# Delta-rule inversion: the transposed inverse turned from the updated one, and the narrow rows turned two tiles later

**Trace summary.** How to read it: one execution, slowest core, us unless ns; L and a number is a source line. 1 busy time by engine, 2 the same in 40 slices (tenths; PEclk the granted TensorE clock), 3 DMA queues, 4 the chain that set the end, 5 groups by cost and what they waited for, 6 DMA issues and landing times. The chain is left out here.

```text
span 5379.0 us, 61794 instructions
## 1 busy us (share of the span) xinstructions
PE 5036.6 (94%) x23862; PEld 4037.5 (75%) x23862; DVE 3028.1 (56%) x5431; ACT 1726.1 (32%) x2636; POOL 704.4 (13%) x493
## 2 busy tenths in 40 slices
PE   8778899999999999988899998999998999989998
PEld 6237678888878888877877686788778876767787
DVE  6577568899204444475555466544565555565433
ACT  3314333333322222232233323333322333323421
POOL 3741002222340000002200001100012000011000
PEclk9789999999999999989999998999989999989999
DMA  2012133555546555520022120222200221212222
GB/s 102 24 47 86 48 108 115 182 182 184 187 149 220 196 192 192 195 83 1 17 83 79 40 90 32 102 97 95 84 31 1 80 71 54 75 40 102 90 97 71
DMA packets 231730, 527.55 MB, mean 98 GB/s; under 512 B 19600, under 2 KB 89488, under 8 KB 230032
## 3 DMA queue, kind: packets, MB, share of 16 engines
q1 hardware_dynamic: 231440, 523.61, 28.8%
HBM read 448.03 MB, written 75.50 MB: 97 GB/s over the span
## 5 line engine op out<-in xcount | busy, mean ns | idle before, releaser
L408 DVE TENSOR_TENSOR weight_low<-ring,weight_high 128x1024 fp32r<-128x1024 f32 (+2 forms) x607 | 711.8, 1173 | 1269.5 <-PE banks L104 1204.1
L396 ACT CAST weight_high<-ring 128x1024 fp32r<-128x1024 f32 (+2 forms) x728 | 729.6, 1004 | 573.2 <-PE banks L104 552.4
L102 PE MATMUL banks<-x_high,weight_high 128*128 128x512 f32 x1856 | 752.9, 406 | 50.4 <-DVE x_low L461 22.9
L104 PE MATMUL banks<-x_high,weight_low 128*128 128x512 f32 x1856 | 732.9, 395 | 0.0
L103 PE MATMUL banks<-x_low,weight_high 128*128 128x512 f32 x1856 | 732.6, 395 | 0.0
L408 POOL TENSOR_TENSOR weight_low<-ring,weight_high 128x1024 fp32r<-128x1024 f32 (+1 forms) x121 | 300.0, 2481 | 2610.3 <-PEq L59 1621.6
L102 PEld LDWEIGHTS banks<-x_high,weight_high 128*128 128x128 f32 x1856 | 355.1, 191 | 163.9 <-issue 76.2
L103 PEld LDWEIGHTS banks<-x_low,weight_high 128*128 128x128 f32 x1856 | 354.8, 191 | 76.5 <-issue 5.8
L102 PE MATMUL banks<-xn_high,weight_high 128*128 128x512 f32 x1024 | 411.0, 401 | 0.7 <-ACT hT L1549 0.7
L104 PEld LDWEIGHTS banks<-x_high,weight_low 128*128 128x128 f32 x1856 | 354.0, 191 | 76.4
L102 PE MATMUL banks<-act_high,weight_high 128*128 128x512 f32 x1024 | 399.3, 390 | 11.1 <-DVE act_low L1760 11.1
(11 more groups left out here) (606 smaller groups left out, 9387.3 us busy)
## 6 DMA issues: line engine op xcount, KB each, us to landing
ring<-in_peer_u SPq DMA_DIRECT2D x128, 512.0 KB, 3.4
ring<-in_peer_v SPq DMA_DIRECT2D x128, 512.0 KB, 3.3
acts<-dot_act SPq DMA_DIRECT2D x128, 256.0 KB, 2.0
gates<-gate_block SPq DMA_DIRECT2D x64, 512.0 KB, 6.0
activations<-acts SPq DMA_DIRECT2D x128, 256.0 KB, 3.6
gates_in<-gates SPq DMA_DIRECT2D x128, 256.0 KB, 3.8
ring<-in_w_up SPq DMA_DIRECT2D x64, 512.0 KB, 3.3
ring<-in_w_down SPq DMA_DIRECT2D x64, 512.0 KB, 3.3
```

Source lines behind the costliest of these rows:

```text
L102: nc.tensor.matmul(out, w_high, x_high, start=start, stop=False)
L104: return nc.tensor.matmul(out, w_low, x_high, start=False, stop=stop)
L396: self.nc.scalar.copy(self.wH[:, g % HIGHS, 0:kc * P], self.ring[:, g % SLOTS, 0:kc * P]).then_inc(self.high_made, 1)
L408: ops.tensor_tensor(self.wL[:, g % LOWS, 0:kc * P], self.ring[:, g % SLOTS, 0:kc * P], self.wH[:, g % HIGHS, 0:kc * P].bitcast(F32), ALU.s ...
```

**Starting point.**

| | us |
|---|---|
| median of 3 runs | 5384.28 (5381.77 to 5384.46) |
| the profiled execution's own time | 5380.81 |
| its span | 5379.0 |
| TensorE matmul (PE) busy | 5036.6 (94%) |
| VectorE (DVE) busy | 3028.1 (56%) |
| ScalarE (ACT) busy | 1726.1 (32%) |
| GpSimd (POOL) busy | 704.4 (13%) |

**Task.**

```python
g = jnp.cumsum(chunks(g), axis=-1)
decay = jnp.exp(jnp.where(incl, g[..., :, None] - g[..., None, :], -jnp.inf))
kb = k * beta[..., None]
a_mat = jnp.where(strict, jnp.einsum('bhcld,bhcmd->bhclm', kb, k) * decay, 0.0)
rhs = jnp.concatenate([v * beta[..., None], kb * jnp.exp(g)[..., None]], axis=-1)
sol = lax.linalg.triangular_solve(a_mat + jnp.eye(L), rhs, left_side=True, lower=True)
u, w = jnp.split(sol, [DV], axis=-1)
```

**Modification.** For all but the last level's jobs, Wᵀ·Tt and its subtraction are left out. Instead TensorE transposes the updated `Tn` of job j-1 after the product of job j, and ScalarE copies it into `Tt`, after its copy of the next W. Two semaphores count the transposes and the copies. In the last level only `Tt` is updated, as before. Apart from that, the narrow rows are turned after tile `at + 6`, and copied at `at + 7`.

```diff
     def pe_at(self, pe, i):
-        if i != self.at + 4:
+        if i != self.at + 6:
             return
...
-        if i == self.at + 5:
+        if i == self.at + 7:
             for n, dst in enumerate(self.dst):
...
+            both = len(jobs) - B4
...
+                    def turn_back(j):
+                        pe.wait_ge(updated, j + 1)
+                        if j >= 2:
+                            pe.wait_ge(n_copied, j - 1)
+                        for t in range(TT):
+                            last = nc.tensor.transpose(banks[2 + j % 2][:, t * P:(t + 1) * P], Tn[:, jobs[j][1], t, :], ident)
+                        last.then_inc(n_turned, 1)
...
                         pe.wait_ge(w_copied, j + 1)
+                        if j >= B4:
+                            pe.wait_ge(n_copied, j - 3 if j < both else min(j - 1, both))
                         if j >= 2:
                             pe.wait_ge(updated, j - 1)
                         for t in range(TT):
                             s = slice(t * P, (t + 1) * P)
-                            last = nc.tensor.matmul(banks[2 + j % 2][:, s], Wb[j % 2][:, t, :], Tt[:, x, t, :], start=True, stop=True)
-                            if k < LEVELS - 1:
+                            if j < both:
                                 last = nc.tensor.matmul(banks[4 + j % 2][:, s], Tt[:, x, t, :], Wb[j % 2][:, t, :], start=True, stop=True)
+                            else:
+                                last = nc.tensor.matmul(banks[2 + j % 2][:, s], Wb[j % 2][:, t, :], Tt[:, x, t, :], start=True, stop=True)
                         last.then_inc(v_done, 1)
+                        if 0 <= j - 1 < both:
+                            turn_back(j - 1)
...
                         nc.scalar.copy(Wb[j % 2], tiles4(banks[j % 2])).then_inc(w_copied, 1)
+                        if 0 <= j - 2 < both:
+                            act.wait_ge(n_turned, j - 1)
+                            nc.scalar.copy(Tt[:, jobs[j - 2][1]], tiles4(banks[2 + j % 2])).then_inc(n_copied, 1)
...
                         dve.wait_ge(v_done, j + 1)
-                        last = nc.vector.tensor_tensor(Tt[:, x], Tt[:, x], tiles4(banks[2 + j % 2]), ALU.subtract)
-                        if k < LEVELS - 1:
+                        if j < both:
                             last = nc.vector.tensor_tensor(Tn[:, x], Tn[:, x], tiles4(banks[4 + j % 2]), ALU.subtract)
+                        else:
+                            last = nc.vector.tensor_tensor(Tt[:, x], Tt[:, x], tiles4(banks[2 + j % 2]), ALU.subtract)
                         last.then_inc(updated, 1)
```

More of the change, by code:

```diff
@@ L2445, in delta_rule @@
             jobs = [(k, x) for k in range(1, LEVELS) for x in range(B4)]
-            with stage(nc, "level_ready w_done w_copied v_done updated t_turned t_copied kv_turned v_scaled k_scaled") as (
-                    block, level_ready, w_done, w_copied, v_done, updated, t_turned, t_copied, turned, v_scaled, k_scaled):
+            both = len(jobs) - B4
+            with stage(nc, "level_ready w_done w_copied v_done updated t_turned t_copied kv_turned v_scaled k_scaled n_turned n_copied") as (
+                    block, level_ready, w_done, w_copied, v_done, updated, t_turned, t_copied, turned, v_scaled, k_scaled, n_turned,
+                    n_copied):
                 @block.gpsimd
```

**Forecast.** The prediction took TensorE as the bound inside the inversion stage. Shorter jobs 35 us, key waits 11 us and projection 12 us summed to 58 us less: 5326 us, 8 times in 10 between 5308 and 5342 us.

**After the run.** New time over old: 0.9877, so faster.

The changed kernel takes 5317.34 us (median of 4 runs, 5306.21 to 5320.85), against 5384.36 us for the kernel before (5381.77 to 5384.46). The ratio is 0.9877, 95% interval 0.9864 to 0.9889: 67 us less. It was forecast at 5326 us, 58 us less.

What follows compares the result with a forecast made beforehand.

Steps and rivals of the forecast that it cites:

- The main cause: Inversion stages: four transposes (0.45 us) replace four products (0.89 us) in 80 jobs, taking 35 us off TensorE at 2.24 us a job.
- That ScalarE and VectorE stay behind TensorE: Inversion: VectorE drops one 0.69 us subtraction, ScalarE gains a 0.58 us copy; both have room, hand-overs one job apart.
- The strongest way to a slower kernel: Inversion: exposed chain costs 80 jobs 0.69 us each (55 us), transposes cost as much as products; 5416 us; slower by over 0.2%: 0.02.
- The three waits in each stage: Inversion: TensorE's 1.18 us waits for scaled key rows vanish, VectorE earlier and TensorE later; about 0.9 us x 12 = 11 us.
- The narrow rows: Projection: of TensorE's 7.11 us idle for the scans, about 6 us come back in each layer, 12 us in all.
- The sum: Whole kernel: inversion jobs 35, key waits 11 and projection 12 make 58 us less, so 5326 us.

**Why the prediction held, and where a term was off.**

**The main cause.** TensorE sets the time of the inversion stages, of which it was busy for 94% before, and an fp32 transpose costs it half of what an fp32 product of the same size does: four transposes take 0.43 us, four products 0.89 us. The change put the one for the other in 80 jobs, so that a job takes 2.22 us and not 2.68. With nothing undone but the form of that instruction, a plain product with the identity in place of the transpose, the kernel took 5349.4 us, 32 us more than the changed kernel's 5317.3 us, and the four stages took 34.5 us more. The forecast took 35 us for this, from 2.68 us a job and 0.45 us for four transposes of other data. The traces give some 36 us, 80 jobs of about 0.45 us. This step held.

**That ScalarE and VectorE stay behind TensorE.** The forecast said that the new chain (update, transpose, copy) has a job's length at each hand-over and stays hidden. It does: TensorE's matmuls show no wait inside the jobs, ScalarE is busy for 113 of 246 us of the stages and VectorE for 105 us. The strongest way to a slower kernel, 5416 us, needed an exposed chain and transposes at the price of products; neither came about.

**The three waits in each stage.** TensorE waited twelve times, three times in each stage, for the keys that VectorE scales, before it turned the next values and keys. The forecast gave 0.9 us for each, 11 us, from a matmul row with 1.18 us of idle time. The row of the weight load, which goes ahead of the matmul, shows 1.34 us; in the changed kernel it shows 0.30 us. That is 3.1 us a stage and 12.5 us in all, 1.5 us over the forecast. The two reasons given were that VectorE comes to the keys a subtraction earlier and that TensorE comes a group of transposes later. Both count: with the subtraction alone left out of the kernel before, the wait fell from 1.34 to 0.74 us and the four stages by 8.8 us; with the tile turned by a product, so that TensorE arrives later still, it vanished, and the four stages were 15.4 us shorter than before. What did not hold is that the two together are worth more than the wait: they take 1.04 us off it, and 0.30 us is left.

**The narrow rows.** The forecast took 6 us a layer, 12 us in all: TensorE would run one tile at once inside the old wait of 7.1 us, then meet the weight half that VectorE writes behind its scans, and pace again behind it. The last wait is in the trace, 1.65 us, but the tile ahead of it did not start at once: it waited 1.00 us for its own low half. The waits of the projection fell by 4.4 us a layer (7.4 to 3.0 us), less than was said. What was missed is the clock: before, TensorE came out of the 7.1 us idle at the lower of its two levels (1.2 GHz) and ran there for 3.4 us in one layer and 5.8 us in the other. The granted clock of each layer's projection was 0.91; without the long wait it is 0.95, and the same 495 matmuls take 3.0 us less in the first layer and 2.3 us less in the second. In the first layer about half of that lies right behind the old wait and the rest in a later half-clock stretch that shrank from 13.6 to 10.2 us whenever the rows were turned later, for a reason that stays open. With the narrow rows turned later and nothing else changed, the kernel took 5367.6 us against 5380.1 us, and the two projections 14.2 us less, not 12. The term failed in its make-up and by 2 us in its size: of the idle time 9 us came back and not 12, and the 5 us of the clock were not counted. That the sum came out so near is in part luck, as the two errors have opposite signs.

**The sum.** 49.9 us in the inversion and 14.2 us in the projections make 64 us, where 58 us were forecast. Of the inversion's, 1.5 us are a shorter slow stretch at the start of two stages, which no term foresaw. The rest of the measured 67 us lies within the scatter: against another 19 runs of the kernel before, at 5380.1 us, the changed kernel is 62.7 us faster, and the new inversion alone gave 49.6 us and the later turning of the narrow rows alone 12.5 us. Code that was not changed moved by up to 15 us from one profiled execution to another.

**What to carry to other kernels.**

Where TensorE is the bound and both a matrix and its transpose are updated in fp32, count instructions: here a product is printed as two and a transpose as one, and it paid to update one matrix and turn it, as the copy and the update had a job's length to hide in. A second look is due at every wait that TensorE is given by a side task: move it behind a tile of work, and count the stretch at the lower clock that follows a long wait as part of its price. Read the cost of an instruction from how far apart its rows start, not from the length of a row.

**What the runs showed that was not expected.**

- Taking away the wait of 7.1 us saved 4.4 us of idle time in each layer, and 3.0 us of slower matmuls in the first and 2.3 us in the second. The half-clock stretch behind the same wait lasted 3.4 us of work in the first layer and 5.8 us in the second, though the wait was 7.11 and 7.12 us long in both: the wait's length alone does not tell what the clock costs.
- The parts add up to some tenths of a microsecond in the traces: the projections took 225.4 us in all kernels with the old place of the narrow rows and 211.2 us in all with the new one, and the inversion 295.8 and 296.0 us or 245.9 and 245.8 us, while the rest of the program varied from 4847 to 4862 us. For a change of some tens of microseconds in a program of 5.4 ms, cutting the trace at fixed instructions is sharper than the total time.
